# Scores of the second self-attention: one fp32 matmul per head, or three fp32r matmuls on split queries and keys

### What is the reference?

```python
def attention_mixer(q, k, v, qn, kn, cos, sin):
    B, L, _ = q.shape
    G = ATT_Q_HEADS // ATT_KV_HEADS
    q = rmsnorm(q.reshape(B, L, ATT_Q_HEADS, HEAD_DIM), qn).transpose(0, 2, 1, 3)
    k = rmsnorm(k.reshape(B, L, ATT_KV_HEADS, HEAD_DIM), kn).transpose(0, 2, 1, 3)
    v = v.reshape(B, L, ATT_KV_HEADS, HEAD_DIM).transpose(0, 2, 1, 3)
    q = apply_rope_2(q, cos, sin).reshape(B, ATT_KV_HEADS, G, L, HEAD_DIM)
    k = apply_rope_2(k, cos, sin)
...
        s = jnp.einsum("bkgqd,bktd->bkgqt", qblk, k).astype(F32) * scale
        p = jax.nn.softmax(s, axis=-1).astype(v.dtype)
        return jnp.einsum("bkgqt,bktd->bkgqd", p, v)
```

### Which lines change?

```diff
+        KH, KL, QH, QL = at(48, "KH", 2, fp32r), at(26, "KL", 2, fp32r), at(53, "QH", 2, fp32r), at(29, "QL", 2, fp32r)
...
                 elif k == "sc":
                     ab, l, c, i = a
                     n = 128 * (i + 1) if ab == "a" else 512
+                    if ab == "b":
+                        w.wait_ge(dve_done, ("qlo", l, c))
+                        w.wait_ge(dve_done, ("kblo", l, 1))
+                        bs = [take(score_bank(ab, i, hh), act_done, ("exp", ab, l, c, i, hh)) for hh in range(2)]
+                        for p, (q, kk) in enumerate(((QH, KH), (QH, KL), (QL, KH))):
+                            for hh in range(2):
+                                half = slice(64 * hh, 64 * hh + 64)
+                                x = e.matmul(bs[hh][:, :], q[half, c % 2, 128 * i:128 * i + 128], kk[half, (c // 2 + hh) % 2, :],
+                                             start=p == 0, stop=p == 2)
+                                if p == 2:
+                                    x.then_inc(*mm_done.up(("sc", ab, l, c, i, hh)))
+                        continue
...
-                        else:
-                            b = take(score_bank(ab, i, hh), act_done, ("exp", ab, l, c, i, hh))
-                            q, kk = QB[half, c % 2, 128 * i:128 * i + 128], KB[half, (c // 2 + hh) % 2, :]
...
                     e.activation(KB[64:128, 1, :], KB[0:64, 0, :], ACT.Copy).then_inc(*act_done.up(("kdup", l)))
+                    e.activation(KH[:, 0, :], KB[:, 0, :], ACT.Copy).then_inc(*act_done.up(("kbhi", l, 0)))
+                    w.wait_ge(dve_done, ("kdup", l))
+                    w.wait_ge(act_done, ("kdup", l))
+                    e.activation(KH[:, 1, :], KB[:, 1, :], ACT.Copy).then_inc(*act_done.up(("kbhi", l, 1)))
+                elif k == "qrope" and a[0] == "b":
+                    l, c = a[1:]
+                    if c > 1:
+                        w.wait_ge(mm_done, ("sc", "b", l, c - 2, 3, 1))
+                    w.wait_ge(dve_done, ("ysum", l, 1, 1, 3))
+                    w.wait_ge(dve_done, ("rope", "b", l, "q", c))
+                    e.activation(QH[:, c % 2, :], QB[:, c % 2, :], ACT.Copy).then_inc(*act_done.up(("qhi", l, c)))
...
                     rope(ab, l, "q", c)
+                    if ab == "b":
+                        w.wait_ge(act_done, ("qhi", l, c))
+                        rest(QH[:, c % 2, :], QL[:, c % 2, :], QB[:, c % 2, :], ("qlo", l, c))
...
                         e.tensor_copy(KB[0:64, 1, :], KB[64:128, 0, :]).then_inc(*dve_done.up(("kdup", l)))
+                        w.wait_ge(dve_done, ("kdup", l))
+                        for j in range(2):
+                            w.wait_ge(act_done, ("kbhi", l, j))
+                            rest(KH[:, j, :], KL[:, j, :], KB[:, j, :], ("kblo", l, j))
```

More of the change, by code:

```diff
@@ L1001, in tensor @@
                     n = 128 * (i + 1) if ab == "a" else 512
+                    if ab == "b":
[10 more added lines that the diff above has]
+                        continue
                     w.wait_ge(dve_done, ("rope", ab, l, "q", c))
[L1003 to L1006, removed]
+                    w.wait_ge(dve_done, ("rope", ab, l, "k", c))
                     for hh in range(2):
                         half = slice(64 * hh, 64 * hh + 64)
-                        if ab == "a":
-                            b = take((S0, S1)[hh], dve_done, ("smax", ab, l, c, i, hh))
-                            q, kk = QA[half, c % 2, 128 * i:128 * i + 128], KA[half, c % 2, 0:n]
-                        else:
-                            b = take(score_bank(ab, i, hh), act_done, ("exp", ab, l, c, i, hh))
-                            q, kk = QB[half, c % 2, 128 * i:128 * i + 128], KB[half, (c // 2 + hh) % 2, :]
+                        b = take((S0, S1)[hh], dve_done, ("smax", ab, l, c, i, hh))
+                        q, kk = QA[half, c % 2, 128 * i:128 * i + 128], KA[half, c % 2, 0:n]
                         e.matmul(b[:, 0:n], q, kk, start=True, stop=True).then_inc(*mm_done.up(("sc", ab, l, c, i, hh)))
```

### What did one profiled run look like?

One profiled execution on the slowest core, in us unless ns is written; L12 is line 12 of the kernel. 1 busy time (PEld: TensorE's weight loads), 2 busy tenths in 40 slices (PEclk: granted clock), 3 DMA queues, 4 the chain that ended last, 5 costly groups with the idle time before them and its releaser, 6 DMA issues.

```text
span 3371.3 us, 40184 instructions
## 1 busy us (share of the span) xinstructions
PE 3293.0 (98%) x15296; PEld 2573.6 (76%) x15296; DVE 1591.8 (47%) x2656; ACT 1290.3 (38%) x1953; POOL 1586.9 (47%) x1234
## 2 busy tenths in 40 slices
PE   8999999999999999999899999999999999999999
PEld 7787777788778767667777888876766777778887
DVE  4566434547444788535543321247864555342020
ACT  4343643333453322544445322232254444443231
POOL 4554345555434553234463555655322435537473
PEclk9999999999999999999999999999999999999999
DMA  4323225332223423222442433342331235334332
GB/s 152 97 88 91 85 88 160 97 100 85 88 75 114 166 76 125 66 72 78 139 156 66 147 104 104 104 137 85 115 92 57 76 110 166 102 115 129 97 94 94
DMA packets 127112, 353.12 MB, mean 105 GB/s; under 512 B 16574, under 2 KB 16894, under 8 KB 126920
## 3 DMA queue, kind: packets, MB, share of 16 engines
q1 hardware_dynamic: 126920, 350.55, 33.3%
HBM read 315.89 MB, written 25.17 MB: 101 GB/s over the span
## 4 chain that ended last, share of the span: by engine, by line
PE 86%; DVE 6%; POOL 3%; issue 2%; ACT 2%; DMA 1%; SPq 0%; DVEq 0%; ACTq 0%; POOLq 0%
PE B L881 25%; PE B L883 24%; PE B L882 24%; PE B L925 2%; POOL WSP L1582 1%; PE B L1015 1%; PE B L1042 1%; PE B L1111 1%; PE B L1204 1%; DMA WRAW<-in_wb 1%; PE B L1092 1%; PE B L986 1%; PE B L977 1%; POOL FACC L1630 1%; DVE B L1671 1%
## 5 line engine op out<-in xcount | busy, mean ns | idle before, releaser
L1582 POOL TENSOR_TENSOR WSP<-WRAW,WSP 128x512 fp32r<-128x512 f32 x1038 | 1364.1, 1336 | 1568.2 <-ACT WSP L1237 1567.7
L881 PE MATMUL B<-H,WSP 128*128 128x512 f32 x2496 | 995.8, 399 | 17.1 <-DVE H L1755 9.3
L883 PE MATMUL B<-H,WSP 128*128 128x512 f32 x2496 | 973.2, 390 | 0.0
L882 PE MATMUL B<-H,WSP 128*128 128x512 f32 x2496 | 972.6, 390 | 0.0
L1237 ACT ACTIVATE WSP<-WRAW 128x1024 fp32r<-128x1024 f32 (+1 forms) x568 | 556.2, 984 | 693.9 <-PE B L883 533.3
L881 PEld LDWEIGHTS B<-H,WSP 128*128 128x128 f32 x2496 | 469.1, 188 | 142.9 <-issue 25.3
L882 PEld LDWEIGHTS B<-H,WSP 128*128 128x128 f32 x2496 | 469.5, 188 | 101.3 <-issue 7.4
L883 PEld LDWEIGHTS B<-H,WSP 128*128 128x128 f32 x2496 | 468.9, 188 | 99.4
L1671 DVE TENSOR_TENSOR B<-B,RN 128x512 f32<-128x512 f32 x194 | 135.1, 697 | 449.9 <-PE B L883 446.9
L881 PE MATMUL B<-YM,WSP 128*128 128x512 f32 x512 | 199.4, 389 | 0.0
L883 PE MATMUL B<-YM,WSP 128*128 128x512 f32 x512 | 199.2, 389 | 0.0
(11 more groups left out here) (425 smaller groups left out, 4825.4 us busy)
## 6 DMA issues: line engine op xcount, KB each, us to landing
WRAW<-in_wb SPq DMA_DIRECT2D x318, 512.0 KB, 3.7
WRAW<-in_wa SPq DMA_DIRECT2D x154, 512.0 KB, 3.8
WRAW<-in_wa SPq DMA_DIRECT2D x48, 256.0 KB, 2.6
WRAW<-in_wb SPq DMA_DIRECT2D x48, 256.0 KB, 2.7
parked<-HYT SPq DMA_DIRECT2D x24, 256.0 KB, 2.1
QA<-RXA SPq DMA_DIRECT2D x64, 64.0 KB, 2.0
xs<-PA SPq DMA_DIRECT2D x16, 256.0 KB, 4.6
WIN<-in_win SPq DMA_DIRECT2D x16, 256.0 KB, 3.1
```

Source lines behind the costliest of these rows:

```text
L881: e.matmul(o, L[0], R[0], start=first, stop=False)
L882: e.matmul(o, L[0], R[1], start=False, stop=False)
L883: return e.matmul(o, L[1], R[0], start=False, stop=last)
L1582: x = e.tensor_tensor(WSP[:, i % NSP, 1, c:c + CUT], WRAW[:, i % NRAW, c:c + CUT], WSP[:, i % NSP, 0, c:c + CUT].bitcast(fp32), ALU.subtract)
```

### How long did it take before?

| what | value |
|---|---|
| median of 3 runs (lowest to highest) | 3372.62 us (3366.08 to 3375.44) |
| profiled execution, its span | 3373.11 us, 3371.3 us |
| TensorE matmul busy | 3293.0 us (98%) |
| VectorE, ScalarE, GpSimd busy | 47%, 38%, 47% |
| chain that ended last, on TensorE | 86% |
| fp32 score matmuls of the second attention | 128 records, median 641 ns, from 1347.9 to 2585.8 us |

### Did it help?

Run time went up by 0.52%.

The changed kernel takes 3388.36 us (median of 6 runs, 3382.74 to 3395.54) against 3374.03 us for the kernel before in the same comparison. The ratio is 1.0052, 95% interval 1.0039 to 1.0065: slower, by 14.3 us between the medians and about 17.5 us by the ratio.

The account below looks back on a forecast made before the run. TensorE, busy 98% of the span, was taken to bound the kernel. 13 us off TensorE, less 5 to 6 us lost at later query tiles, gave net about -8 us: 3365 us, range 3352 to 3377.

Parts of the forecast that it names:

- 5 to 6 us lost to new waits: Six later query tiles, ScalarE waiting for the rotation and VectorE for ScalarE between softmax rows, at about 1 us each.
- The step on the first query tile: Before the first scores: tile turned at 1346.5, split ready about 1348.0 against old start 1347.87, a delay of 0.2 us.
- ScalarE's idle time of 7.5 us: At the first query tile, around the old score start of 1347.87: ScalarE idle 7.5 us, so only 0.2 us delay.
- The term for the later tiles: Between two softmax rows: ScalarE waits for the rotation, VectorE for ScalarE; six tiles at about 1 us, 5 to 6 lost.
- 12.1 us that TensorE already waited for the exponentials: Between softmax rows at later query tiles: TensorE said to wait 12.1 us in 10 cases already, making splits there worse.
- The saving in the passes: Second attention's score units: six fp32r matmuls overlapping pairwise save about 0.4 us in each of 32 units, 13 us.
- the old unit: Two fp32 scores in the second attention: 1.71 us between surrounding matmuls, two ordinary ones taking 0.46, so about 1.25 us.
- The strongest way to the other side: Score units: six passes don't overlap, 1.4 us instead of 1.25, 5 us more; with 6 us new waits, 3384 us.

### Why was the prediction wrong?

I forecast a net gain of about 8 us, as 13 us saved by the passes less 5 to 6 us lost to new waits. Measured were 14.3 us lost between the medians, outside the range. By the runs, each against the kernel before beside it, these are 3.2 us saved by the passes, about 2.5 lost to the keys' split, for which I had nothing, and 15.1 lost to the query split.

**The main cause is the query split, not the passes.** With the kernel before left as it was and only the queries split beside it by ScalarE and VectorE, into tiles that nothing reads, the time rose from 3372.77 to 3387.48 us, 14.7 us. With everything else of the change in place and the queries left whole, it was 3372.03 us. The split makes two engines that work in order wait for each other: ScalarE stood 12.2 us waiting for rotations and VectorE 9.5 us waiting for ScalarE's copies, and what stood behind these waits, the split of the weights and the copies out of TensorE's transposes, reached TensorE late. With both parts made on VectorE alone the time was 3378.06 us, 10.3 less than the changed kernel; the 6.0 us above the kernel with whole queries are the added VectorE work.

**The step on the first query tile failed.** I took ScalarE's idle time of 7.5 us there as free and counted 0.2 us, by the time at which the lower queries would be ready. But that idle time comes after a weight copy, at 1340.66 us, and in the new order the query copy stands before it. ScalarE waited 5.01 us for the rotation, the weight copy moved to 1347.57 and GpSimd's subtraction behind it, and TensorE waited 1.24 us for weights in the first layer and 1.92 in the second. In the trace the stretch from the first score unit to the second grew by 1.1 and 3.4 us, where I had allowed 0.2. With this one tile per layer split on VectorE alone the time was 3382.75 us, 5.6 less than the changed kernel.

**The term for the later tiles was right in kind and too small.** I foresaw that ScalarE would wait for the rotation and VectorE for ScalarE, at about 1 us for each of six tiles. In the trace the score units beside which these tiles are split took longer by 4.3 and 4.6 us at the second tile of a layer, and by 1.5 at each third and fourth, 14.8 in all. At the second tile of the first layer the query copy stood behind two exponentials and a weight copy of 1.05 us. VectorE stood 1.97 us, then subtracted for 1.36, and the copy out of TensorE's transposes began 5.16 us after the rotation's last step began, where it had been 0.94. I had priced the two operations, not the queue in front of the first. With the later tiles split on VectorE alone the time was 3381.95 us, 6.4 less than the changed kernel. I had also leaned on 12.1 us that TensorE already waited for the exponentials; 8.4 of these are weight loads, and the matmuls had waited 3.7 us in 4 cases.

**The saving in the passes was sized too high.** I put it at 0.4 us in each of 32 units, 13 us. That the two heads' passes run pairwise together was right: each pair takes one step of 0.22 to 0.34 us. "TensorE: Matmul & The Clock Gate" in the Trainium skill, in "Part 3: Packing small matmuls — row/col tiling", says that matmuls in different row groups run at the same time; the trace agrees, with six passes in 0.89 us. But I took 0.8 to 0.9 us against 1.25 for the old unit. The old price held the slower steps into and out of the unit, and the new one only 0.1 to 0.2 us for them. Over the same edges as the old price the new unit takes 1.09 us (steps of 0.32, 0.89 and 0.34, less two ordinary ones of 0.23). From the first score to the next projection it went from 1.06 to 0.89 us: 0.17 in place of 0.4. Alternating the heads also needs both score banks free at once, a wait for which I had nothing: TensorE's wait for the exponentials rose from 1.8 to 5.6 us in the first layer. With the passes alone and nothing split, the score stages of the traced execution were no shorter than before (108.74 and 108.81 us against 108.64). The time was 3369.55 us against 3372.77, a gain of 3.2 us where I had 13.

**The strongest way to the other side was named wrongly.** I put it on passes that don't overlap, at 5 us, together with 6 us of waits. The passes overlap (six in 0.89 us, not 1.4); the waits alone were enough. That the end I named for it, 3384 us, lies near the 3388.36 measured is luck.

The keys' split costs about 2.5 us by two runs whose intervals overlap, so its size stays open.

### What carries over to other kernels?

In this kernel an operation added to an engine that works in order cost the wait in front of it, for everything behind it in that engine's list. So look up which work stands behind the new place and who waits for that, not only how long the engine is idle there. A two-part split that goes from one engine to another and back pays both queues: on one engine this one cost 6 us, on two 15 to 16. And a comparison of prices must cut old and new at the same edges.

### What did the runs show of the hardware?

The steps around a score unit of 64-row tiles in the changed kernel were 0.32 us from the last projection matmul to the first pair of passes (1348.83 to 1349.15), 0.34 and 0.22 to the next two pairs, 0.33 back to a projection matmul and 0.34 to the one after, against 0.23 for ordinary projection matmuls: about 0.2 us more at each edge, in two steps of 0.1. That the tile size is the cause isn't shown; behind transposes on full 128-row tiles the first projection matmul also took a step of 0.31 us (1387.06 to 1387.37 in the kernel before).

A long stall could also be followed by slower matmuls. In the changed kernel TensorE was busy 1.85 of the 6 us from 1372 on; in the next 6 us the granted clock was 0.76 of the full 2.4 GHz, part of it at the lower level of 1.2 GHz. The columns are stretch, its length, busy us of TensorE, its weight loads, VectorE, ScalarE and GpSimd, granted clock, DMA share and GB/s:

```profile
1372.00:1378.00 6.00, 1.85 (x13) 1.38 (x14) 5.24 (x12) 3.06 (x6) 1.18 (x2) 0.95 0.27 87
1378.00:1384.00 6.00, 6.00 (x26) 2.89 (x26) 0.00 (x0) 1.19 (x2) 1.93 (x2) 0.76 0.01 3
```

At 0.76 those 6 us hold about 1.4 us of loss (6 x 0.24, an estimate) that no wait in the list shows. The second layer did the same at its second tile, with 4.20 us busy of 7 and then 0.72 over 6 us; the kernel before had 1.00 from 1372 to 1384. It didn't come after every stall: behind the same wait of 2.54 us for the exponentials the clock was 0.50, the lower level, for 1.7 us in the first layer of the kernel with nothing split, and 1.00 there in the changed one, whose second layer had 0.53.
